# Top-k rounds of the prompt blocks taken together, attention steps two tiles sooner, and the sample's index choice in three parts

## The chip, the cores and the metric

The kernel runs on one core of one Trainium2 chip. The core has five engines that run side by side and meet at semaphores: TensorE (PE) multiplies matrices and transposes, VectorE (DVE) and ScalarE (ACT) work on elements, GpSimd (POOL) does elementwise work and indirect DMAs, SyncE (SP) issues DMAs. The metric is the time of one execution on the device in microseconds (us); less is better.

## What is computed

One inference step of a one-layer decoder, for a prompt of 512 tokens and for 8 sample rows that each extend a cache of 1024 tokens. All data is float32. Cut to what matters here:

```python
mi = mixer_inputs(rms_norm(xp), pos)          # h @ w_in, split into 31 column tiles of 128
h_m = mlstm_prompt(...)                       # 4 heads of 128
# indexer: score = sum_h iw[h] * relu(iq[h] . ik); keep the best keys of each query
def indexer_topk(iq, iw, ik, q_pos, topk):
    s = einsum('bqhd,bld->bqhl', iq, ik)
    score = where(key_pos <= q_pos, einsum('bqh,bqhl->bql', iw, relu(s)), -inf)
    return top_k(score, topk)                 # 128 of up to 512 (prompt), 256 of 1025 (sample)
y_a = sparse_attend(q, k_sel, v_sel)          # 4 heads of 128, softmax over the kept keys
mk, mv = memory_kv(mem_prompt)                # 256 memory tokens
x = finish_layer(x, y_m, y_a, mk, mv, ...)    # w_out, cross-attention, ConvFFN
# the sample: the same; its keys and values are gathered from a paged cache at the kept indices
row = page_table[sel // 128] * 128 + sel % 128
```

## The kernel before

Every product with a weight is made of three float32r products (high and low parts): PE multiplies `whi` and `wlo` with `ahi` and `alo`. ACT casts a weight tile to `whi` (`split_hi`, L2856), POOL subtracts it for `wlo` (L2818), two tiles ahead of PE.

The input projection runs over 31 column tiles: iq, iq, ik with the gates (0 to 2), the query heads aq (3 to 6), the key heads ak (7 to 10), av (11 to 14), and mq, mk, mv, mo (15 to 30). A tile is four quarters of 12 matmuls each (L237). After quarter q of tile n each engine does the steps that the table `HOOKS[(n, q)]` lists, in its own queue: PE, ACT and DVE each walk the same table and wait for one another by semaphores. Every engine is in order, so a step that waits holds all that stands behind it on its engine. ACT does its hooks of quarters 0 to 2 ahead of the cast and the copy of the tile. The steps:

- `gather:c` turns a quarter of the sample's indexer keys (fetched by an indirect DMA that `pool_hooks` issues) on PE, copies them on ACT, and multiplies them with the sample's indexer queries (L387). `sidx` brings the sample's scores into `srow`, 16 rows of 513 (two halves for each of 8 sample rows).
- `idx_score:k` computes the index scores of prompt block k (128 queries, (k+1) * 128 keys): four matmuls (L369), four relus on ACT (L464), weighted sums on DVE (L591, L593). `idx_rounds` and `idx_sel:k` take the best 128 of each row: 16 rounds of `max` (L580) and `match_replace` (L581), and then the bias `selb` (L610).
- `turn:aq0` and so on transposes a head of a tile to token order on PE (L409, the sample's rows L413), ACT copies it to `rw` (L505, L506), DVE sums its squares (L690); `norm` scales it and applies the rotary angles on DVE (L683, L684, L314 to L317); `back` turns it back on PE (L421). `head_s` does it for the sample's rows. ACT's `turn` of a head waits until DVE has finished the head before, since `rw` is used again.
- `rounds:n` takes n rounds of the sample's top 256: `max`, `max_index`, `match_replace` (L634 to L636) on `srow`, 32 rounds in all.
- `att:i` is step i of prompt attention (16 pairs of head and query block): PE turns the probabilities of i-1 (L946), makes the scores of i (L952) and the output of i-2 (L960); DVE scales the probabilities of i-1 (L990) and takes the masked maximum of i (L998); ACT takes the exponentials (L976) and copies (L971, L981).
- `ml_prep` prepares the gates of the mLSTM heads.

What follows the projection is written out in `pe_mixers`, `act_mixers`, `vec_mixers`: the steps of attention that are left (from `ATT_FIRST` on), the split of their output into `ahi` and `alo` (L1491, L1505), the memory tokens (scaled on ACT, L869, turned on PE, L882, split into `hmhi` and `hmlo`, L890 and L897), the end of the sample's index choice (`vec_sidx`: merge of the two halves by a matmul, L642, and then the page lookup, L667 to L677), the row transposes (`pe_satt_rows`, L1013) that release POOL's gather of keys (L1032), and the mLSTM heads (`vec_ml`, from its masked maximum, L1308).

## Time and profile before

| | |
|---|---|
| time, median of 3 runs | 1350.2 us (1338.63 to 1350.8) |
| the profiled execution | 1348.92 us, span 1347.2 us |
| busy: PE, DVE, ACT, POOL | 1149.3, 585.3, 489.5, 398.0 us |
| mean granted clock of TensorE | 0.893 |
| the projection's products end | 396.4 us |
| first masked maximum of the mLSTM heads | 461.3 us |

A row of the profile's timeline gives start, duration, engine, line, operation, output<-input and shape, and in brackets how long the engine had been idle and what released it. Names are the kernel's tiles (PS is PSUM).

### The profile page before, as it was taken

The page shows a single profiled execution, that of the slowest core. Times are in us where ns is not written, and L with a number is a line of the kernel's source. Part 1 is how long each engine was busy: PE and PEld are TensorE (multiplying, and loading weights), DVE is VectorE, ACT ScalarE, POOL GpSimd, SP SyncE. Part 2 cuts the span into 40 slices and gives each one's busy share as a digit, 9 for nine tenths or more (in the row PEclk, how much of TensorE's full clock was granted, in tenths as well). Part 3 has the DMA queues.
Part 4 walks back from the last instruction along what each step waited for, and adds up shares of the span by engine and source line. Part 5 has one row for each costly group of instructions (what it writes and reads, how often), then busy time and mean ns, then how long its engine had stood idle before and what let it go on. Part 6 is the DMA issues. An engine that isn't in the chain of part 4 may idle for free.

```text
span 1347.2 us, 20030 instructions
## 1 busy us (share of the span) xinstructions
PE 1149.3 (85%) x7911; PEld 1009.4 (75%) x7911; DVE 585.3 (43%) x1109; ACT 489.5 (36%) x886; POOL 398.0 (30%) x200
## 2 busy tenths in 40 slices
PE   3788967668785588799887999978999999999998
PEld 3778857567783245678887986633999999998997
DVE  3405475786566566645404135460333333430000
ACT  5232242323244255223223443230445555543112
POOL 2212211112220112364232215430244444443442
PEclk9977778779897577898899999987999999999999
DMA  5223211113130122565171212852232333322222
GB/s 143 63 52 78 63 31 33 40 56 95 32 96 15 39 59 61 164 188 165 56 247 51 62 48 94 297 185 65 63 87 86 92 94 94 93 87 81 86 86 91
DMA packets 165331, 121.82 MB, mean 90 GB/s; under 512 B 7383, under 2 KB 154421, under 8 KB 164974
## 3 DMA queue, kind: packets, MB, share of 16 engines
q1 hardware_dynamic: 149536, 96.35, 23.9%
q10 hardware_dynamic: 12848, 14.08, 3.2%
q0 software_dynamic: 2880, 10.49, 2.9%
q8 instruction: 43, 0.70, 0.2%
q14 instruction: 24, 0.20, 0.0%
HBM read 111.81 MB, written 9.27 MB: 90 GB/s over the span
## 4 chain that ended last, share of the span: by engine, by line
PE 64%; DVE 15%; issue 9%; ACT 7%; DMA 3%; POOL 2%; ACTq 1%; DVEq 0%; SPq 0%; POOLq 0%
PE PS L237 42%; PE PS L1966 3%; PE PS L387 2%; PE PS L911 2%; PE PS L2438 1%; ACT ikc L470 1%; PE PS L1926 1%; PE PS L1912 1%; DMA raw<-in_w_cv 1%; POOL wlo L1674 1%; DVE tk L581 1%; PE PS L952 1%; PE PS L1213 1%; DVE tiny L580 1%; PE PS L1895 1%
## 5 line engine op out<-in xcount | busy, mean ns | idle before, releaser
L1674 POOL TENSOR_TENSOR wlo<-raw,whi 128x1024 fp32r<-128x1024 f32 x84 | 200.9, 2393 | 397.2 <-ACT whi L830 397.2
L237 PE MATMUL PS<-ahi,whi 128*128 128x260 f32 (+1 forms) x1408 | 301.1, 296 | 15.5 <-POOL wlo L2818 9.9
L237 PE MATMUL PS<-alo,whi 128*128 128x260 f32 (+1 forms) x1408 | 292.7, 291 | 0.0
L237 PE MATMUL PS<-ahi,wlo 128*128 128x260 f32 (+1 forms) x1408 | 292.0, 290 | 0.0
L237 PEld LDWEIGHTS PS<-ahi,whi 128*128 128x128 f32 (+1 forms) x1408 | 227.1, 197 | 19.3 <-POOL wlo L2818 10.1
L237 PEld LDWEIGHTS PS<-alo,whi 128*128 128x128 f32 (+1 forms) x1408 | 226.5, 196 | 0.0
L237 PEld LDWEIGHTS PS<-ahi,wlo 128*128 128x128 f32 (+1 forms) x1408 | 226.1, 196 | 0.0
L830 ACT CAST whi<-raw 128x1024 fp32r<-128x1024 f32 x108 | 113.1, 1048 | 308.3 <-PE PS L237 257.2
L2818 POOL TENSOR_TENSOR wlo<-raw,whi 128x1024 fp32r<-128x1024 f32 (+1 forms) x31 | 73.0, 2356 | 293.6 <-ACT whi L2856 293.6
L2565 DVE SCALAR_TENSOR_TENSOR PS<-ub,cw,PS 128x512 f32<-128x512 f32 x44 | 33.2, 755 | 157.5 <-ACT PS L2543 157.5
L237 PE MATMUL PS<-gHi,whi 128*128 128x260 f32 x352 | 71.1, 283 | 0.0
L237 PE MATMUL PS<-gHi,wlo 128*128 128x260 f32 x352 | 70.8, 282 | 0.0
L237 PE MATMUL PS<-gLo,whi 128*128 128x260 f32 x352 | 70.8, 282 | 0.0
L844 POOL TENSOR_TENSOR wlo<-raw,whi 128x1024 fp32r<-128x1024 f32 x18 | 43.2, 2402 | 62.9 <-ACT whi L830 62.7
L2657 DVE TENSOR_TENSOR xT<-xT,PS 128x520 f32 x8 | 5.6, 696 | 122.8 <-PE PS L237 122.8
L2856 ACT CAST whi<-raw 128x1024 fp32r<-128x1024 f32 (+1 forms) x31 | 32.1, 1037 | 61.4 <-PE PS L237 60.7
L237 PEld LDWEIGHTS PS<-gLo,whi 128*128 128x128 f32 x352 | 54.3, 188 | 0.0
L237 PEld LDWEIGHTS PS<-gHi,whi 128*128 128x128 f32 x352 | 54.2, 188 | 0.1
L237 PEld LDWEIGHTS PS<-gHi,wlo 128*128 128x128 f32 x352 | 54.2, 188 | 0.0
L911 PE MATMUL PS<-hmhi,whi 128*128 128x256 f32 x128 | 41.5, 324 | 5.2 <-ACT mk_t L927 2.8
L1032 POOL DMA_INDIRECT skv<-in_cache_k,rowT x16 | 15.4, 962 | 103.1 <-DVE rowT L1020 56.2
L911 PE MATMUL PS<-hmlo,whi 128*128 128x256 f32 x128 | 39.4, 308 | 0.0
(515 smaller groups left out, 1946.8 us busy)
## 6 DMA issues: line engine op xcount, KB each, us to landing
raw<-in_w_up SPq DMA_DIRECT2D x44, 512.0 KB, 3.8
raw<-in_w_in SPq DMA_DIRECT2D x30, 512.0 KB, 3.8
ckv<-in_cache_mem_v SPq DMA_DIRECT2D x8, 1024.0 KB, 5.4
raw<-in_w_down SPq DMA_DIRECT2D x16, 448.0 KB, 3.8
raw<-in_w_ck SPq DMA_DIRECT2D x8, 512.0 KB, 4.5
raw<-in_w_cv SPq DMA_DIRECT2D x8, 512.0 KB, 5.2
raw<-in_w_out SPq DMA_DIRECT2D x8, 512.0 KB, 4.3
ckv<-in_cache_mem_k ACTq DMA_DIRECT2D x4, 1024.0 KB, 8.3
```

Source lines behind the costliest of these rows:

```text
L237: ins = nc.tensor.matmul(out[0:m, half, 0:HALF], w[:, s, k, 0:m], x[:, k0 + k, half * HALF:(half + 1) * HALF], start=(first and k == 0 and ...
L387: m = nc.tensor.matmul(bank[:, j:j + H], ikc[:, p0:p0 + 4, :].rearrange("d a r -> d (a r)"), iqS[:, :, b], start=True, stop=True)
L470: S(nc.scalar.copy(ikc[:, :, g * 8:(g + 1) * 8].rearrange("d q r -> d r q"), bank[0:D_IDX, :].rearrange("d (r q) -> d r q", r=8)), bank_re ...
L830: nc.scalar.copy(whi[:, s], raw[:, s]).then_inc(hi_full[s], 1)
L844: nc.gpsimd.tensor_tensor(wlo[:, s], raw[:, s], whi[:, s].bitcast(F32), ALU.subtract).then_inc(split_full[s], 1)
L911: m = nc.tensor.matmul(PJ[1][:, s, 0:NMEM], w[:, s, k, :], x[:, k, :], start=(k == 0 and j == 0), stop=(k == KT - 1 and j == 2))
L1032: nc.gpsimd.indirect_dma_start(skv[:, b % 2, t, :], None, table, bass.IndirectOffsetOnAxis(ap=rowT[:, t, b:b + 1], axis=0)).then_inc(skv_f ...
L1674: nc.gpsimd.tensor_tensor(wlo[:, s], raw[:, s], whi[:, s].bitcast(F32), ALU.subtract).then_inc(split_full[s], 1)
L1966: m = nc.tensor.matmul(PJ[o][:, half, 0:2 * P], w[:, k, o * P:(o + 1) * P], x[:, 4 * part + k, half * 2 * P:(half + 1) * 2 * P], start=(k ...
L2565: V(v.scalar_tensor_tensor(c, ub[:, s, r, 1:1 + SEQ], cw[:, 1, f:f + 1], c, ALU.mult, ALU.add))
L2818: g.tensor_tensor(wlo[:, s, :, 0:w], raw[:, s, :, 0:w], whi[:, s, :, 0:w].bitcast(F32), ALU.subtract).then_inc(split_full[s], 1)
L2856: a.copy(whi[:, s, :, 0:w], raw[:, s, :, 0:w]).then_inc(hi_full[s], 1)
```

## The change

Three things are changed, without a change in the arithmetic. The scores of prompt blocks 1 to 3 and their rounds move forward, and each block's 16 rounds are taken in one go in `idx_sel`; the second to fourth gathers and `sidx` move forward by one to three quarters. The sample's rounds begin at tile 14 instead of 18 and are all issued inside the projection (32 instead of 25). Attention steps begin at tile 20, quarter 2, instead of tile 22, quarter 2, and follow at three quarters of a tile instead of four, so that 14 of them instead of 9 lie in the projection. `vec_sidx` is cut into a copy of the indices, a merge and a lookup in two pieces, which stand between the attention steps that are left, and the memory tokens and the split of the attention output come behind the row transposes.

```diff
-        ATT_FIRST = 9
+        ATT_FIRST = 14
         for i in range(ATT_FIRST):
-            at((90 + 4 * i) // 4, (90 + 4 * i) % 4, f"att:{i}")
-        for n in range(18, 31):
-            at(n, 1, f"rounds:{1 if n == 18 else 2}")
-        ROUNDS = [1, 1, 1, 1, 1, 1, 1]
+            at((82 + 3 * i) // 4, (82 + 3 * i) % 4, f"att:{i}")
+        for n in range(14, 31):
+            at(n, 1, f"rounds:{1 if n < 16 else 2}")
...
         def vec_idx_sel(dve, qt):
-            vec_idx_rounds(dve, TOPK_P // 8 - idx_now[1])
             n = (qt + 1) * P
             acc = tk[:, qt % 2, 0:n]
+            take_rounds(acc, tiny[:, 24:32], TOPK_P // 8)
...
-        def vec_sidx(dve):
+        def vec_sidx_halves(dve):
+            vec_rounds(dve, TOPK_S // 8 - rounds_done[0])
+            V(nc.vector.tensor_copy(svals[:, 1], sidx[:]), halves_ready)
+
+        def vec_sidx_merge(dve):
...
+        def vec_sidx_lookup(dve, p0, p1):
...
-            for p in range(1, NPG):
+            for p in range(p0, p1):
                 V(v.tensor_scalar(passed, rowf[:], float(PAGE * p), e[:, p:p + 1], ALU.is_ge, ALU.mult))
                 V(v.tensor_tensor(acc, acc, passed, ALU.add))
-            V(v.tensor_copy(rowf[:], acc), rows_found)
+            if p1 == NPG:
+                V(v.tensor_copy(rowf[:], acc), rows_found)
...
-            c = {2: 0, 8: 1, 10: 2, 13: 3}.get(n)
+            c = {2: 0, 8: 1, 10: 2, 12: 3}.get(n)
...
         def pe_mixers(pe):
             for i in range(ATT_FIRST, N_ATT + 2):
                 pe_att(pe, i)
-                if i == ATT_FIRST + 4:
-                    pe_mem_in(pe)
-            pe_sidx_merge(pe)
+                if i == ATT_FIRST:
+                    pe_sidx_merge(pe)
+            pe_mem_in(pe)
             pe_satt_rows(pe)
...
             act_split_att(act)
+            for j in range(4):
+                act_mem_hi(act, j)
...
         def vec_mixers(dve):
+            vec_sidx_halves(dve)
             for i in range(ATT_FIRST, N_ATT + 2):
                 vec_att(dve, i)
-                if i - ATT_FIRST < len(ROUNDS):
-                    vec_rounds(dve, ROUNDS[i - ATT_FIRST])
-                n = i - ATT_FIRST
-                if n in (6, 7):
-                    vec_mem_lo(dve, 2 * n - 12)
-                    vec_mem_lo(dve, 2 * n - 11)
+                if i == ATT_FIRST:
+                    vec_sidx_merge(dve)
+                elif i == ATT_FIRST + 1:
+                    vec_sidx_lookup(dve, 1, 4)
+                elif i == ATT_FIRST + 2:
+                    vec_sidx_lookup(dve, 4, NPG)
+            vec_satt_rows(dve)
             for h in range(H):
                 vec_split_y(dve, alo[:, H + h, 0:SEQ], z_a[:, 2 * H + h, 0:SEQ], ahi[:, H + h, 0:SEQ], h + 1)
-            vec_sidx(dve)
-            vec_satt_rows(dve)
+            for j in range(4):
+                vec_mem_lo(dve, j)
```

Of the table `HOOKS`, the steps that moved, as (tile, quarter): `idx_score` of blocks 1, 2, 3 from (6, 3), (9, 2), (12, 2) to (5, 3), (6, 3), (8, 2); `idx_sel` from (9, 2), (12, 2), (18, 2) to (7, 1), (8, 3), (9, 1); `gather` 1, 2, 3 from (9, 1), (11, 3), (13, 3) to (9, 0), (11, 0), (13, 0), the last ahead of `turn:aq1`; `sidx` from (14, 3) to (14, 0). The changed kernel's line numbers are lower by 3 to 11.

On DVE, around the second key head (tile 17). `rt` is a finished head, `rw` the head in work; in the kernel before, its sum (L690) comes behind rounds of prompt block 3 on `tk`:

```order
L316 TENSOR_TENSOR rt<-rw 128x4x64
L317 TENSOR_TENSOR rt<-rw 128x4x64
L580 MAX tiny<-tk 128x8
L581 MATCH_REPLACE tk<-tiny,tk 128x512
L580 MAX tiny<-tk 128x8
L581 MATCH_REPLACE tk<-tiny,tk 128x512
L690 TENSOR_REDUCE tiny<-rw 128x4
L683 TENSOR_TENSOR rw<-rw,tiny 128x512
```

In the changed kernel, at the same place:

```order
L313 TENSOR_TENSOR rt<-rw 128x4x64
L314 TENSOR_TENSOR rt<-rw 128x4x64
L684 TENSOR_REDUCE tiny<-rw 128x4
L623 MAX svals<-srow 16x8
L624 MAX_INDEX sidx<-svals,srow 16x8
L625 MATCH_REPLACE srow<-svals,srow 16x513
L623 MAX svals<-srow 16x8
L624 MAX_INDEX sidx<-svals,srow 16x8
L625 MATCH_REPLACE srow<-svals,srow 16x513
L677 TENSOR_TENSOR rw<-rw,tiny 128x512
```

The rounds of block 3 are gone from behind the finished head, and two rounds of the sample, on `srow`, stand between the sum of a head and its scaling.

On DVE, behind the projection. Before, the end of the attention steps and the beginning of the index choice; L897 are the memory tokens, L1505 the split of the attention output:

```order
L1000 TENSOR_SCALAR tiny<-tiny 128x1
L634 MAX svals<-srow 16x8
L635 MAX_INDEX sidx<-svals,srow 16x8
L636 MATCH_REPLACE srow<-svals,srow 16x513
L897 SCALAR_TENSOR_TENSOR hmlo<-PS,gains,hmhi 128x256 x4
L989 RECIPROCAL tiny<-tiny 128x1
L990 TENSOR_SCALAR aw<-aw,tiny 128x512
L897 SCALAR_TENSOR_TENSOR hmlo<-PS,gains,hmhi 128x256 x4
L1505 TENSOR_TENSOR alo<-z_a,ahi 128x512 x4
L649 CAST svals<-sidx 16x256
L653 COPY srow<-PS 8x512
L655 TENSOR_TENSOR maskf<-svals,srow 8x256
```

In the changed kernel the copy of the indices (L637) stands ahead of step 14's scaling, and the merge (L643) behind its masked maximum (L990):

```order
L625 MATCH_REPLACE srow<-svals,srow 16x513
L637 CAST svals<-sidx 16x256
L981 RECIPROCAL tiny<-tiny 128x1
L982 TENSOR_SCALAR aw<-aw,tiny 128x256
L990 ISA aw,tiny<-PS,selb 128x384
L990 ISA tiny 128x1
L992 TENSOR_SCALAR tiny<-tiny 128x1
L643 COPY srow<-PS 8x512
L645 TENSOR_TENSOR maskf<-svals,srow 8x256
```

The memory tokens and the split, eight and four instructions, now stand behind the row copies (L1012 to L1016) and ahead of the first instruction of the mLSTM heads (L1300):

```order
L671 COPY rowf<-srow 8x256
L1012 CAST rowT<-PS 128x16
L1013 COPY maskT<-PS 128x16
L1014 TENSOR_TENSOR iwb<-z_a 128x32
L1016 COPY ya_s<-z_a 128x32
L1497 TENSOR_TENSOR alo<-z_a,ahi 128x512 x4
L889 SCALAR_TENSOR_TENSOR hmlo<-PS,gains,hmhi 128x256 x8
L1300 TENSOR_TENSOR md<-mb,posm 128x512
```

On PE, behind the projection. Before, from the memory tokens (L882) on:

```order
L882 MATMUL PS<-ident,mem_in 128x128 x16
L946 MATMUL PS<-ident,aw 128x128 x2
L952 MATMUL PS<-z_a 128x384
L960 MATMUL PS<-aw,av_tok 128x128
L946 MATMUL PS<-ident,aw 128x128 x3
L952 MATMUL PS<-z_a 128x512
L960 MATMUL PS<-aw,av_tok 128x128 x2
L946 MATMUL PS<-ident,aw 128x128 x4
L960 MATMUL PS<-aw,av_tok 128x128 x7
L642 MATMUL PS<-svals,ident 8x512
L1013 MATMUL PS<-ident,rowf 128x8 x2
L1015 MATMUL PS<-ident,maskf 128x8 x2
```

In the changed kernel, from the output of step 12 to the mLSTM rows (L1186):

```order
L952 MATMUL PS<-aw,av_tok 128x128
L631 MATMUL PS<-svals,ident 8x512
L938 MATMUL PS<-ident,aw 128x128 x3
L944 MATMUL PS<-z_a 128x512
L952 MATMUL PS<-aw,av_tok 128x128 x2
L938 MATMUL PS<-ident,aw 128x128 x4
L952 MATMUL PS<-aw,av_tok 128x128 x7
L874 MATMUL PS<-ident,mem_in 128x128 x16
L1005 MATMUL PS<-ident,rowf 128x8 x2
L1007 MATMUL PS<-ident,maskf 128x8 x2
L1186 MATMUL PS<-rows,rowsel 128x512 x2
```

The merge matmul (L631) is behind step 14 and the turning of the memory tokens (L874) behind all steps and ahead of the row transposes (L1005).

## Rows read from the trace of the kernel before

**Rows 1.** Four stretches: length, busy PE, PEld, DVE, ACT, POOL, PEclk, DMA share, GB/s.

```profile
100.00:168.20 68.20, 60.64 (x398) 55.96 (x399) 32.72 (x89) 20.18 (x30) 16.97 (x9) 0.75 0.28 70
168.20:298.20 130.00, 84.58 (x563) 78.52 (x563) 97.09 (x178) 43.40 (x89) 19.32 (x8) 0.78 0.15 39
298.20:396.40 98.20, 85.10 (x652) 81.07 (x651) 64.83 (x165) 32.50 (x67) 21.39 (x9) 0.95 0.25 73
396.40:461.30 64.90, 28.43 (x109) 19.75 (x107) 41.27 (x117) 23.56 (x49) 6.59 (x4) 0.63 0.07 18
```

**Rows 2.** What PE waited for from 168.2 to 298.2: total, times, longest.

```profile
PE PS L421 <- ACT rw L506: 26.7, 4, 16.1
PE PS L413 <- ACT s_tok L511: 6.2, 1, 6.2
```

**Rows 3.** Timeline of PE, tiles 13 to 16.

```profile
201.67 6.99 PE L387 MATMUL PS<-iqS,ikc 64*128 64x4 f32 x32 [1.25 <-ACTq L472]
...
246.63 1.09 PE L421 MATMUL PS<-ident,rt 128*128 128x128 f32 x4 [16.13 <-ACT rw L506]
```

**Rows 4.** Instructions on tile tk: duration min/median/max in ns, first and last start.

```profile
L580 DVE MAX8 tiny<-tk x48: 427/561/696, 104.7 to 275.0; 128x8 f32<-128x256 f32 x16, 128x8 f32<-128x384 f32 x16, 128x8 f32<-128x512 f32 x16
...
L581 DVE MATCH_REPLACE8 tk<-tiny,tk x48: 407/543/677, 105.2 to 275.8; 128x256 f32<-128x256 f32 x16, 128x384 f32<-128x384 f32 x16, 128x512 f32<-128x512 f32 x16
...
L593 DVE SCALAR_TENSOR_TENSOR tk<-tk,iw_tok x9: 483/618/753, 102.7 to 180.6; 128x256 f32<-128x256 f32 x3, 128x384 f32<-128x384 f32 x3, 128x512 f32<-128x512 f32 x3
```

**Rows 5.** Timeline of DVE: two sample rounds in a row.

```profile
380.45 0.68 DVE L634 MAX8 svals<-srow 16x8 f32<-16x513 f32 x1
...
382.74 0.68 DVE L634 MAX8 svals<-srow 16x8 f32<-16x513 f32 x1
```

**Rows 6.** Timeline of ACT: the third relu of block 3.

```profile
179.09 0.60 ACT L464 ACTIVATE tk<-PS 128x512 f32<-128x512 f32 x1 [5.41 <-DVE tk L591]
```

**Rows 7.** Instructions of line L314 on rw, as in rows 4.

```profile
L314 DVE TENSOR_TENSOR rw<-rw,rope_m x16: 424/426/2566, 185.2 to 292.6; 128x256 f32<-128x256 f32 x16
```

**Rows 8.** Timeline of POOL, a weight split in tile 17.

```profile
261.74 2.37 POOL L2818 TENSOR_TENSOR wlo<-raw,whi 128x1024 fp32r<-128x1024 f32 x1 [4.46 <-ACT whi L2856]
```

**Rows 9.** Timeline of PE, late tiles of the projection.

```profile
361.75 0.66 PE L946 MATMUL PS<-ident,aw 128*128 128x128 f32 x4 [4.20 <-DVE aw L990]
...
393.48 0.66 PE L946 MATMUL PS<-ident,aw 128*128 128x128 f32 x4 [0.16 <-DVE aw L990]
...
394.78 0.49 PE L237 MATMUL PS<-ahi,whi 128*128 128x260 f32 x2
```

**Rows 10.** The chain of waits, tile 27: start, us, what.

```profile
366.74 4.30 PE PS L237 x36
```

**Rows 11.** Timeline of DVE behind the projection.

```profile
430.51 0.69 DVE L998 CUSTOM_DVE_ANT_0 aw<-PS,selb 128x512 f32<-128x512 f32 x1 [2.80 <-PE PS L952]
...
433.72 1.66 DVE L897 SCALAR_TENSOR_TENSOR hmlo<-PS,gains,hmhi 128x256 fp32r<-128x256 f32 x4
...
441.43 2.88 DVE L1505 TENSOR_TENSOR alo<-z_a,ahi 128x512 fp32r<-128x512 f32 x4 [3.77 <-ACT ahi L1491]
...
450.40 0.28 DVE L664 TENSOR_SCALAR rowf<-rowf 8x256 f32<-8x256 f32 x1
```

**Rows 12.** Timeline of PE behind the projection.

```profile
420.63 1.93 PE L882 MATMUL PS<-ident,mem_in 128*128 128x128 f32 x16
...
436.02 1.11 PE L946 MATMUL PS<-ident,aw 128*128 128x128 f32 x4 [4.89 <-DVE aw L990]
...
444.67 1.87 PE L642 MATMUL PS<-svals,ident 16*8 16x512 f32 x2 [4.55 <-DVE svals L649]
...
457.96 0.38 PE L1013 MATMUL PS<-ident,rowf 8*128 8x8 f32 x2 [11.42 <-DVE rowf L677]
```

**Rows 13.** Timeline of ACT behind the projection.

```profile
411.08 1.15 ACT L869 ACTIVATE mem_in<-mem_in,mss 128x1024 f32<-128x1024 f32 x1
...
440.16 0.58 ACT L981 COPY z_a<-PS 128x512 f32<-128x512 f32 x1 [2.40 <-PE PS L960]
```

More of the change, by code:

```diff
@@ L275, in vec_norm @@
                                             hi[:, k - 1, 0:width].bitcast(F32), ALU.subtract).then_inc(nlo_ready, 1)
-        HOOKS = {(3, 1): ["misc"], (5, 2): ["idx_back"], (6, 0): ["gather:0"], (6, 3): ["idx_score:1"], (9, 1): ["gather:1"],
[2 rows of a table removed]
+        HOOKS = {(3, 1): ["misc"], (5, 2): ["idx_back"], (5, 3): ["idx_score:1"], (6, 0): ["gather:0"], (6, 3): ["idx_score:2"],
[2 rows of a table added]
                  (19, 1): ["turn:mq0"], (20, 2): ["turn:mq1"], (21, 1): ["turn:mq2"], (21, 2): ["turn:mq3"]}
@@ L594, in vec_idx_score @@
             V(v.tensor_tensor(acc[:, qt * P:n], acc[:, qt * P:n], negm[:], ALU.add))
-            idx_now[:] = [qt, 0]
-        idx_now = [0, 0]
-        def vec_idx_rounds(dve, n):
-            qt, done = idx_now
-            take_rounds(tk[:, qt % 2, 0:(qt + 1) * P], tiny[:, 24:32], n)
-            idx_now[1] = done + n
         def vec_idx_sel(dve, qt):
             v = nc.vector
-            vec_idx_rounds(dve, TOPK_P // 8 - idx_now[1])
             n = (qt + 1) * P
             acc = tk[:, qt % 2, 0:n]
+            take_rounds(acc, tiny[:, 24:32], TOPK_P // 8)
             o = (0, 2, 5)[qt - 1]
@@ L783, in vec_hooks @@
                     vec_ml_prep(dve)
-                elif what == "idx_rounds":
-                    vec_idx_rounds(dve, int(arg))
                 elif what == "idx_sel":
@@ L1533, in act_mixers @@
                     act_mem_scale(act, n - 2)
-                elif n in (5, 6):
-                    act_mem_hi(act, 2 * n - 10)
-                    act_mem_hi(act, 2 * n - 9)
             act_split_att(act)
+            for j in range(4):
+                act_mem_hi(act, j)
             for h in range(H):
```

19 lines of the change are left out of this document (8 added, 11 removed), and 4 rows, old and new, of the table HOOKS.

## Prediction

> **What bounds the kernel now.** I read the stretches first, then the waits of TensorE (PE) in the two poor ones, then the VectorE (DVE) rows behind those waits. The changed steps all lie ahead of 461.3 us; what follows is the same code in the same order and hangs on what precedes it, so time won before that point is taken as kept.
>
> The stretches [rows 1] show three regimes. Up to 168.2 us PE is busy 60.6 of 68.2 us while DVE has work for 32.7 only. From 168.2 to 298.2, the tiles in which the eight query and key heads are normalised, PE is busy 84.6 of 130 us and DVE 97.1: DVE is the bound. From 298.2 to 396.4, the rest of the projection, PE is busy 85.1 of 98.2. From 396.4 to 461.3 there is no product left: PE works 28.4 of 64.9 us, DVE 41.3, each waiting for the other.
>
> In the second stretch PE's largest waits are 26.7 us ahead of turning heads back (L421), 16.1 of them at once, and 6.2 us ahead of a turn [rows 2, 3]. The releaser named is ScalarE (ACT), but ACT copies the next head only when DVE has finished the last, so DVE's queue is what PE waits for. In that queue stand the top-k rounds of prompt blocks 2 and 3.
>
> **The change part by part.** The sum is against the profiled execution, 1348.9 us; it lies 1.3 us under the median of the three runs shown.
>
> *Rounds of the prompt blocks, all ahead of the heads.* For the 512 columns of block 3 a round takes 0.69 us for the maximum and 0.68 for the replacement [rows 4]: 16 rounds are 22.0 us. Six rounds of block 2 (384 columns, 0.56 + 0.54) are 6.6, and block 3's three weighted adds of 0.75 are 2.3. Together 30.9 us of DVE work leave 168.2 to 298.2 and go where DVE has 35.5 us idle [rows 1]. Into the stretch come sample rounds: ten by tile 19 instead of three. One lasts 2.29 us, from the start of one maximum to the next (380.45, 382.74) [rows 5], so seven more are 16.0. Net 14.9 us less on DVE.
>
> Against this stands ACT's order. Block 3's third relu on ACT waits for the weighted product of the first on DVE (5.4 us in the trace) [rows 6]. In the changed order that DVE instruction stands behind the 16 rounds of block 1, and ACT's cast of the weights of tile 10 and its copies for the second gather behind that relu. Following the queues from 100 us on, I get block 1's rounds finished some 7 us after ACT has reached that relu; PE, one quarter of a tile and part of another later, waits about 4.5. That lies ahead of tile 12 and is paid for by block 3's scoring being gone from tile 12. I find DVE through the rounds of block 3 near 172 us and PE at the first head near the same time, so the first head starts without delay. The bounds of this meeting are 0 and 10 us late.
>
> The fourth gather moves from behind the second head's step (13, 3) to before its turn (13, 0). Its score matmuls alone are 7.0 us of PE [rows 3]; for that long DVE has nothing to do but the head already done. I take 2 us as lost, since the wait at (13, 1) of before is shorter by as much; bounds 0 and 7. So the first term is **-13 us**, bounds -18 and 0.
>
> Two-tensor instructions of DVE in the heads stretch from 0.43 to 2.57 us where a POOL split starts under them [rows 7, 8]; four of the eight heads of the trace met one, and I keep four. The Trainium skill, "SBUF — State Buffer", section "SBUF: two separate sides", says that a DVE instruction with two inputs in SBUF and a GpSimd instruction lock each other out for a whole instruction. By that rule the rounds, with one input, gave some splits a place where they cost nothing, and fewer rounds stand between the heads now. The trace agrees: no round is longer than its kind [rows 4].
>
> *Steps 0 to 13 inside the projection, three quarters of a tile apart instead of four.* Five more steps fall between products. One costs PE 1.30 us where DVE is in time (393.48 to 394.78) [rows 9]: +6.5. What is new is the spacing. Step i+1 needs the probabilities of step i, which DVE scales; where a pair of rounds lies between, DVE is ready 1.0 (maximum) + 4.6 (pair) + 0.6 (scale) = 6.2 us after the scores. Three quarters are 36 matmuls, 4.3 us [rows 10]. Nine of the thirteen gaps hold a pair of rounds. In three of them a turn of mk, with its own wait, fills the difference; one holds the gate preparation, with the 4.2 us wait that before has too [rows 9]; five are left (ahead of steps 4, 7, 10, 11, 12) at 1.0 to 1.9 us, together 7. In the stretch full of waits PE was granted 0.78 of its clock, in the next one 0.95 [rows 1]; for slower matmuls behind the new waits I add 3. So **+17 us** for the second term. Bounds: +6.5 if hooks fill every gap, +27.5 if all five wait the 4.2 us of the row.
>
> *The tail.* Before, 64.9 us from the end of the last product to the first masked maximum of the mLSTM heads [rows 1]. After, counted from the end of the last product (us, running sum):
> - DVE still has step 13's pair of rounds, of which some 1.6 us remain, then the index copy and the scaling: 2.6.
> - Step 14, transposes and scores about 1.2 us at the projection's clock, maximum and its scale 0.9: 4.7.
> - Merge matmul 1.9 and the comparison up to the clipping, 444.67 to 450.68 [rows 11, 12], 6.0 us: 10.7. The exponential of step 14 is hidden behind it.
> - Scaling 0.6, step 15's transposes and scores 2.8 [rows 11], maximum 0.9: 15.0.
> - Page lookup, from there to the row transposes at 457.96 [rows 12], 7.2 us in two parts with step 15's scaling of 0.7 after the first. PE's and ACT's last pieces start after the first 3.6 + 0.7: 19.3. The second 3.6 runs beside them.
> - From step 15's transposes to the copied output, 436.02 to 440.74 [rows 12, 13], 4.7: 24.0. ACT then scales the second half of the memory tokens, 1.2 [rows 13]: 25.2. PE turns them, 1.9 [rows 12]: 27.1. Only then the row transposes, 0.6: 27.7.
> - DVE: four short row copies 1.0, the split of the attention output 2.9 [rows 11], the low parts of the memory tokens, twice 1.66 [rows 11]: 34.9. Then comes the masked maximum.
>
> So 35 instead of 64.9: **-30 us**. What is uncovered by the change is the memory-token chain, 1.2 + 1.9 + 3.3 us and the split of 2.9, which stood beside attention steps; it is in the sum. Bounds: -36 (the split and the low parts beside ACT and PE) and -20 (each PE piece at the lower clock, 1.2 GHz, and ACT's casts late).
>
> PE's product for the sample's first key rows, ahead of the first mLSTM product, then falls in that wait instead of behind it; I count **-1**. The key gather on POOL starts 7 us ahead of the masked maximum instead of 2, with nothing waiting for it. The earlier index gathers and the memory-token load on SP cost nothing: their queues are ahead of their users in the trace.
>
> Sum: -13 + 17 - 30 - 1 = -27, so 1348.9 - 27 = **1322 us**.
>
> **The rivals.**
> - *DVE takes back what it gave.* If the heads win nothing (0 instead of -13): 1335. The same comes out if the five gaps wait 4.2 us each, and both together 1345. For it: DVE's queue is the bound there and ten sample rounds now stand between a head's sum and its scaling, each a delay of the next head. Against: the count of DVE work falls by 14.9 us. A milder form: all eight heads instead of four meet a POOL split, 4 x 2.1 = +8: 1330. That is the rule of the Trainium skill's page named above at its worst.
> - *Slower.* DVE falls so far behind when step 0 comes that each of the thirteen gaps waits 4.2 us: 55 instead of the 10 taken: -27 + 45 = +18, 1367. It decides from the point where DVE's work in a tile, a pair of rounds 4.6 and 1.33 steps of some 2.4, 7.8 us, passes PE's, 5.8 of products, 1.33 x 1.3 and about 1.2 of turns, 8.7. The 0.9 us between is thin, but a backlog shrinks with every tile, and PE waiting lengthens its side.
> - *The tail doesn't shrink as said*: the four steps left and the memory tokens run one after another through three engines, and the tail wins 10 instead of 30: 1342.
>
> **How the numbers follow.** Forecast, 1312 to 1332: 0.62, in which the split variant has 0.1. More gain than that (tail -36, no new waits): 0.08. DVE takes back, 1333 to 1345: 0.16. Tail short, about 1342: 0.08. Slower: 0.06. A measurement of this kernel tells about 1% from no change, 1336.7 and under against the median. Of the 0.24 in the two middle rivals some 0.09 lies under that: faster 0.79, same 0.15, slower 0.06. The range 1309 to 1341 leaves out some 0.2: the slower case, the far ends of the two rivals, and a gain of more than 40.
>
> **What would show it.** PE's wait of 16.1 us is below 12; the last head is turned back near 284 instead of 297; the projection ends within 8 us of 396, with attention waits of 1 to 2 us at five places; from its end to the masked maximum 35 us. Rounds of block 3 end by 175. I am wrong if ACT is held at the third relu of block 3 for more than 10 us, if PE waits over 3 us at most of steps 4 to 13, or if the memory tokens are turned more than 30 us after the last product.

## The result, and the profile after

The changed kernel takes 1334.5 us (median of 17 executions, 1331.5 to 1341.2), the kernel before 1346.2 (17 executions, 1334.6 to 1350.8): a ratio of 0.9932, 95% interval 0.9915 to 0.9949. The forecast was 1322 in a range of 1309 to 1341. The time lies in the range and the sign was right, but the gain is 9 to 12 us where 27 were worked out. The profiled execution took 1337.24 us, its span is 1335.5.

A tile of the projection is 48 products on L237, so the ends of the tiles can be counted off in PE's timeline. Counted so, an end lies 0.2 to 1.3 us behind the tile's last product, tile 19's some 1 us in every trace; a difference of two traces is good to some 0.3 us. That cuts the two traces at the same places:

| us from the start | before | after | won or lost in the stretch |
|---|---|---|---|
| end of tile 12 | 176.7 | 181.1 | +4.4 |
| end of tile 19 | 289.4 | 283.8 | -10.0 |
| last product of the projection | 396.5 | 415.2 | +24.3 |
| first masked maximum | 461.3 | 453.9 | -26.1 |
| end of the span | 1347.2 | 1335.5 | -4.3 |

The sum of the last column is -11.7. Put beside the terms: the heads gave -5.6 up to tile 19's end where -13 stood in the sum, the projection cost 24.3 instead of 17, the tail gave 26.1 instead of 30, and 4.3 came behind, where 1 had been counted. Each of the three large terms is inside its bounds, and all three are off to the same side.

The busy times after, in the stretches of [rows 1] cut at the same events (the first head's copy, the last head turned back, the last product, the first masked maximum); the columns are length, PE, PEld, DVE, ACT, POOL, granted clock, DMA share, GB/s:

```profile
100.00:176.40 76.40, 66.83 (x432) 61.23 (x431) 66.17 (x157) 22.11 (x30) 15.13 (x9) 0.77 0.23 56
176.40:291.90 115.50, 81.24 (x557) 77.91 (x556) 86.16 (x141) 41.22 (x85) 20.84 (x9) 0.80 0.18 48
291.90:415.10 123.20, 100.28 (x699) 93.21 (x698) 69.96 (x184) 38.84 (x84) 21.80 (x9) 0.89 0.20 59
415.10:453.90 38.80, 19.86 (x64) 12.48 (x63) 23.80 (x65) 17.68 (x33) 8.89 (x6) 0.64 0.17 48
```

DVE was filled ahead of the heads as foreseen (66.2 us of work instead of 32.7 in a stretch 8 us longer). In the heads DVE's work fell by 11 us, from 97.1 to 86.2, but its busy share is 75% in both kernels: a quarter of the time it waits. It isn't a full queue that sets the pace there.

What PE waited for in the stretch of the heads, which answers to [rows 2] (total, times, longest):

```profile
PE PS L418 <- ACT rw L503: 19.6, 5, 8.2
PE PS L410 <- ACT s_tok L508: 4.9, 1, 4.9
```

The wait of 16.1 us of [rows 3] is gone, as predicted (8.2, bound 12); three of 3.2 to 4.2 us stand beside it. One head after the other now looks like this in the timeline of all engines (start, duration, engine, line, operation, in brackets the idle time before):

```profile
237.26 0.69 DVE L684 TENSOR_REDUCE tiny<-rw 128x4 f32<-128x512 f32 x1 [1.82 <-ACTq L510]
237.98 0.68 DVE L623 MAX8 svals<-srow 16x8 f32<-16x513 f32 x1
...
239.01 0.30 ACT L486 ACTIVATE tiny<-tiny,epsc 128x4 f32<-128x4 f32 x1
239.34 0.21 ACT L487 ACTIVATE tiny<-tiny 128x4 f32<-128x4 f32 x1
...
242.54 0.69 DVE L677 TENSOR_TENSOR rw<-rw,tiny 128x512 f32<-128x512 f32 x1
...
244.20 2.46 POOL L2811 TENSOR_TENSOR wlo<-raw,whi 128x1024 fp32r<-128x1024 f32 x1 [15.21 <-ACT whi L2849]
...
244.45 2.50 DVE L312 TENSOR_TENSOR rw<-rw,rope_m 128x256 f32<-128x256 f32 x1
...
248.36 0.42 DVE L314 TENSOR_TENSOR rt<-rw 128x256 f32<-128x256 f32 x1
...
248.82 0.60 ACT L502 ACTIVATE rw<-PS 128x512 f32<-128x512 f32 x1 [4.21 <-DVE rt L314]
249.45 0.58 ACT L503 COPY rw<-PS 128x512 f32<-128x512 f32 x1
250.18 1.08 PE L418 MATMUL PS<-ident,rt 128*128 128x128 f32 x4 [3.80 <-ACT rw L503]
250.47 0.69 DVE L684 TENSOR_REDUCE tiny<-rw 128x4 f32<-128x512 f32 x1 [1.68 <-ACTq L510]
```

Read from sum to sum, 237.26 to 250.47, this is a circle of 13.2 us: sum 0.7, two sample rounds 4.6, scaling and rotary 6.2 (of them 2.1 the stretch under POOL's split), ACT's two copies of the next head 1.7, in which DVE idles, and the next sum. Of what the circle needs, only ACT's two short instructions on the sum (L486, L487) lie under something else, the rounds. The sample's rounds stand inside the circle, and PE's turning back hangs on it.

PE's waits from the last head to the last product; before, one step waited 4.2 us for its probabilities [rows 9] and none for a bank:

```profile
PE PS L938 <- DVE aw L982: 7.6, 4, 3.5
PE PS L410 <- ACT mk_tok L503: 7.0, 4, 1.8
PE PS L938 <- ACT mv_tok L503: 3.7, 2, 1.8
PE PS L410 <- ACT sv L508: 1.9, 1, 1.9
```

The two of these that the kernel before has as well, from 298.2 to 396.4:

```profile
PE PS L413 <- ACT mk_tok L506: 7.0, 4, 1.8
PE PS L946 <- DVE aw L990: 4.4, 2, 4.2
```

The waits ahead of steps 4, 7, 8, 10, 11 and 12 in the changed kernel:

```profile
331.00 0.66 PE L938 MATMUL PS<-ident,aw 128*128 128x128 f32 x4 [0.55 <-DVE aw L982]
...
355.48 0.52 PE L938 MATMUL PS<-ident,aw 128*128 128x128 f32 x3 [1.84 <-ACT mv_tok L503]
...
372.26 1.12 PE L938 MATMUL PS<-ident,aw 128*128 128x128 f32 x4 [3.54 <-DVE aw L982]
...
389.32 0.44 PE L938 MATMUL PS<-ident,aw 128*128 128x128 f32 x2 [1.93 <-DVE aw L982]
...
397.22 0.52 PE L938 MATMUL PS<-ident,aw 128*128 128x128 f32 x3 [1.84 <-ACT mv_tok L503]
...
404.96 0.66 PE L938 MATMUL PS<-ident,aw 128*128 128x128 f32 x4 [1.61 <-DVE aw L982]
```

The tail, in the timelines of PE and DVE, answers to [rows 11, 12]:

```profile
417.26 2.13 DVE L982 TENSOR_SCALAR aw<-aw,tiny 128x256 f32<-128x256 f32 x1
...
428.96 0.90 PE L938 MATMUL PS<-ident,aw 128*128 128x128 f32 x3 [4.84 <-DVE aw L982]
...
436.98 1.12 PE L938 MATMUL PS<-ident,aw 128*128 128x128 f32 x4 [4.56 <-DVE aw L982]
...
443.00 3.54 PE L874 MATMUL PS<-ident,mem_in 128*128 128x128 f32 x16 [1.91 <-ACT mem_in L861]
...
447.85 2.87 DVE L1497 TENSOR_TENSOR alo<-z_a,ahi 128x512 fp32r<-128x512 f32 x4
450.75 3.23 DVE L889 SCALAR_TENSOR_TENSOR hmlo<-PS,gains,hmhi 128x256 fp32r<-128x256 f32 x8
453.90 0.68 DVE L1300 TENSOR_TENSOR md<-mb,posm 128x512 f32<-128x512 f32 x1
```

The memory tokens are uncovered at the end, as the sum had it, though at 3.5 us on PE instead of 1.9, since PE was granted 0.64 of its clock here; and PE waits 4.8 and 4.6 us ahead of the two last steps while the page lookup runs.

### The profile page after: what moved, and what is told of

It is laid out like the page before. It is cut to its first block, busy times and chain, and to the rows that moved or that the text cites. A ratio compares the mean times of both kernels' runs of the same rounds, so it can differ in the third digit from the quotient of the medians.

```text
span 1335.5 us, 20030 instructions
## 1 busy us (share of the span) xinstructions
PE 1156.1 (87%) x7911; PEld 1017.1 (76%) x7911; DVE 598.8 (45%) x1109; ACT 489.7 (37%) x886; POOL 398.2 (30%) x200
## 3 DMA queue, kind: packets, MB, share of 16 engines
q1 hardware_dynamic: 149536, 96.35, 24.2%
## 4 chain that ended last, share of the span: by engine, by line
PE 49%; issue 8%; DVE 6%; ACT 3%; DMA 2%; POOL 1%; ACTq 0%; SPq 0%; DVEq 0%; POOLq 0%
PE PS L237 32%; PE PS L1959 3%; PE PS L903 2%; PE PS L2431 1%; PE PS L1919 1%; PE PS L1905 1%; DMA raw<-in_w_cv 1%; POOL wlo L1667 1%; PE PS L1205 1%; PE PS L1888 1%; PE PS L1215 1%; PE PS L1374 1%; DMA ckv<-in_cache_mem_v 1%; PE PS L1247 1%; PE PS L1217 1%
## 5 line engine op out<-in xcount | busy, mean ns | idle before, releaser
L237 PE MATMUL PS<-ahi,whi 128*128 128x260 f32 (+1 forms) x1408 | 303.6, 298 | 15.5 <-POOL wlo L2811 9.9
L237 PE MATMUL PS<-ahi,wlo 128*128 128x260 f32 (+1 forms) x1408 | 294.1, 292 | 0.0
L237 PE MATMUL PS<-alo,whi 128*128 128x260 f32 (+1 forms) x1408 | 294.1, 292 | 0.0
L237 PEld LDWEIGHTS PS<-ahi,whi 128*128 128x128 f32 (+1 forms) x1408 | 230.2, 199 | 18.8 <-POOL wlo L2811 10.1
L237 PEld LDWEIGHTS PS<-alo,whi 128*128 128x128 f32 (+1 forms) x1408 | 228.2, 198 | 0.0
L237 PEld LDWEIGHTS PS<-ahi,wlo 128*128 128x128 f32 (+1 forms) x1408 | 227.9, 198 | 0.0
L237 PE MATMUL PS<-gHi,whi 128*128 128x260 f32 x352 | 71.1, 283 | 0.0
L237 PE MATMUL PS<-gHi,wlo 128*128 128x260 f32 x352 | 70.8, 282 | 0.0
L237 PE MATMUL PS<-gLo,whi 128*128 128x260 f32 x352 | 70.7, 282 | 0.0
L237 PEld LDWEIGHTS PS<-gLo,whi 128*128 128x128 f32 x352 | 54.3, 188 | 0.0
L237 PEld LDWEIGHTS PS<-gHi,whi 128*128 128x128 f32 x352 | 54.2, 188 | 0.1
L237 PEld LDWEIGHTS PS<-gHi,wlo 128*128 128x128 f32 x352 | 54.2, 188 | 0.0
L903 PE MATMUL PS<-hmhi,wlo 128*128 128x256 f32 x128 | 39.4, 308 | 0.0
```

The costliest lines, as they stand in the source:

```text
L237: ins = nc.tensor.matmul(out[0:m, half, 0:HALF], w[:, s, k, 0:m], x[:, k0 + k, half * HALF:(half + 1) * HALF], start=(first and k == 0 and ...
L903: m = nc.tensor.matmul(PJ[1][:, s, 0:NMEM], w[:, s, k, :], x[:, k, :], start=(k == 0 and j == 0), stop=(k == KT - 1 and j == 2))
```

## The experiments

Twelve kernels, all made from the changed kernel, called the base below. Ratios are against the kernel before, run beside each on the same chip; the base stands at 0.9932 in this measure. The base ran 17 times, rounds_20 and gather3_late eight times, best3 six, att3_10 twice, the others four times; the last three columns are from one profile of each.

| kernel | median us | ratio, 95% interval | tile 19 ends | last product | masked maximum |
|---|---|---|---|---|---|
| base (the change) | 1334.5 | 0.9932 (0.9915 to 0.9949) | 283.8 | 415.2 | 453.9 |
| rounds_split | 1328.4 | 0.9877 (0.9846 to 0.9908) | 273.4 | 405.6 | 444.4 |
| rounds_20 | 1334.7 | 0.9919 (0.9887 to 0.9951) | 267.7 | 397.5 | 457.6 |
| dve_split | 1320.5 | 0.9823 (0.9790 to 0.9857) | 269.8 | 401.3 | 440.0 |
| gather3_late | 1337.5 | 0.9961 (0.9925 to 0.9997) | 285.0 | 415.1 | 453.8 |
| att4 | 1327.6 | 0.9874 (0.9841 to 0.9907) | 284.1 | 397.4 | 448.1 |
| att3_10 | 1329.6 | 0.9893 (0.9833 to 0.9952) | 281.6 | 401.7 | 451.3 |
| att_before | 1322.9 | 0.9846 (0.9787 to 0.9905) | 283.0 | 390.2 | 442.9 |
| mem_early | 1324.9 | 0.9847 (0.9817 to 0.9877) | 284.2 | 415.3 | 447.7 |
| combo1 | 1306.9 | 0.9730 (0.9667 to 0.9793) | 269.4 | 382.5 | 425.8 |
| best1 | 1305.1 | 0.9715 (0.9661 to 0.9768) | 270.4 | 377.2 | 423.7 |
| best2 | 1304.3 | 0.9709 (0.9662 to 0.9757) | 264.2 | 379.6 | 426.4 |
| best3 | 1300.9 | 0.9672 (0.9633 to 0.9711) | 270.8 | 375.2 | 422.2 |

### The heads: is it the amount of DVE work, or a chain?

**rounds_split.**

```diff
         for n in range(14, 31):
-            at(n, 1, f"rounds:{1 if n < 16 else 2}")
+            if 16 <= n < 20:
+                HOOKS[(n, 0)].insert(0, "rounds:1")
+            at(n, 1, f"rounds:{1 if n < 20 else 2}")
```

> Of the two sample rounds in tiles 16 to 19 one stands ahead of the head's sum on DVE, the other behind it as in the changed kernel. Theory: the eight heads are a chain of latencies (finished head, ACT's two copies of the next, DVE's sum, rounds, scaling, rotary), in which DVE idles 1.7 us during ACT's copies; one round fits into that idle time, so four heads are 1.7 us shorter each: tile 19 ends near 277 instead of 283.8, and the time is about 1328 where the changed kernel has 1334.5. Rival: the amount of DVE work sets the pace; no work is taken away, tile 19 ends at 284 and the time stays within 2 us of 1334.5.

Measured: tile 19 ends at 273.4, 10.4 us sooner, with the same instructions on DVE, one round of each pair in another place; 1328.4 us. DVE's timeline, with the round now ahead of the sum:

```profile
243.72 0.68 DVE L625 MAX8 svals<-srow 16x8 f32<-16x513 f32 x1
...
246.22 0.69 DVE L686 TENSOR_REDUCE tiny<-rw 128x4 f32<-128x512 f32 x1 [0.25 <-ACTq L512]
```

Not all of the 10.4 is the order: seven heads have an instruction stretched by a POOL split here where all eight of the base have one, and that is 2.0 us. Some 8 are left. The rival falls: the instructions on DVE are the same and the pace isn't.

**rounds_20.**

```diff
-        for n in range(14, 31):
-            at(n, 1, f"rounds:{1 if n < 16 else 2}")
+        for n in range(20, 31):
+            at(n, 1, "rounds:2")
```

> No sample rounds in tiles 14 to 19; two a tile from 20 on as in the changed kernel, and the ten that are left, 23 us, in one go behind the projection. Theory (the heads are a chain of latencies and the rounds stand in it, only the 1 us of ACT's scaling beneath them being free): tile 19 ends 10 x 2.29 - 6 x 1 = 17 us sooner, at 267, and the time is 1334.5 - 17 + 23 = 1340. Rival (the amount of DVE work sets the pace): 23 us sooner, 261. Rival (PE's own work and waits set it): 284, and the time 1357.

Measured: tile 19 ends at 267.7, 16.1 us sooner, against the 17 of the chain, the 23 of the amount and the 0 of PE. But only six heads have a stretched instruction here, two fewer than in the base, which is 4.1 us; so the ten rounds alone (three of them stood in the heads before, too) cost some 12 us there, 1.2 each of their 2.29, and that the sum came so near to 17 is in part chance. Behind the projection they cost 21.3 (a tail of 60.1 instead of 38.8), so that the masked maximum comes 3.7 us later than in the base. The time, 1334.7, is 5 under the expectation by what came behind that maximum.

**dve_split.** The low parts of the weights of tiles 14 to 21 are made on DVE:

```diff
+        def vec_wlo(dve, n):
+            s, u = uses(n)
+            dve.wait_ge(hi_full[s], u + 1)
+            nc.vector.tensor_tensor(wlo[:, s], raw[:, s], whi[:, s].bitcast(F32), ALU.subtract).then_inc(split_full[s], 1)
...
+        DVE_WLO = range(14, 22)
+
         def vec_hooks(dve, n, q):
+            if q == 0 and n + 1 in DVE_WLO:
+                vec_wlo(dve, n + 1)
...
-                pool.wait_ge(hi_full[s], u + 1)
...
+                if n not in DVE_WLO:
+                    pool.wait_ge(hi_full[s], u + 1)
...
```

> The low parts of the weights of tiles 14 to 21 are made by DVE instead of POOL, ahead of the next head's sum, where DVE idles during ACT's copies. Theory: a POOL split under a head's two-tensor instructions costs the chain 2.05 us a head, eight times; DVE's own split of about 1.4 us lies in idle time, so tile 19 ends near 270 instead of 283.8 and the time is about 1322. Rival 1, the amount of DVE work sets the pace: 16.4 us of stretched instructions go and 11.2 us of splits come, tile 19 ends near 279. Rival 2, the stretched instructions lie in slack: tile 19 ends at 284 or later and the time is 1335 or more.

Measured: tile 19 ends at 269.8, 14.0 us sooner; 1320.5 us. DVE's timeline over one head:

```profile
241.45 1.22 DVE L764 TENSOR_TENSOR wlo<-raw,whi 128x1024 fp32r<-128x1024 f32 x1
243.03 0.69 DVE L684 TENSOR_REDUCE tiny<-rw 128x4 f32<-128x512 f32 x1 [0.35 <-ACTq L510]
...
248.32 0.69 DVE L677 TENSOR_TENSOR rw<-rw,tiny 128x512 f32<-128x512 f32 x1
...
252.07 0.42 DVE L314 TENSOR_TENSOR rt<-rw 128x256 f32<-128x256 f32 x1
```

The circle is 11.1 us (from 241.42, the end of one head, to 252.49) instead of 13.3. The split of 1.22 us fills the idle time ahead of the sum, and no instruction of a head is stretched any more. In the base all eight heads have one of 2.1 to 2.6 us, in the kernel before five of eight.

**gather3_late.** The gather of tile 13 and `sidx` at their places of before, the sample's rounds from tile 15 on, two each.

```diff
-                 (11, 0): ["gather:2"], (13, 0): ["gather:3"], (14, 0): ["sidx"], (26, 0): ["ml_prep"],
+                 (11, 0): ["gather:2"], (13, 3): ["gather:3"], (14, 3): ["sidx"], (26, 0): ["ml_prep"],
...
-        for n in range(14, 31):
-            at(n, 1, f"rounds:{1 if n < 16 else 2}")
+        for n in range(15, 31):
+            at(n, 1, "rounds:2")
...
-            c = {2: 0, 8: 1, 10: 2, 12: 3}.get(n)
+            c = {2: 0, 8: 1, 10: 2, 13: 3}.get(n)
```

> The fourth gather and the bringing of the sample's scores stay where the kernel before has them (tile 13, quarter 3, and tile 14, quarter 3), and the sample's rounds begin at tile 15 with two. Theory: the 10 us that DVE waits between the first and the second head of the changed kernel move behind the second head; tile 19 ends within 3 us of 283.8 and the time is 1332 to 1338. Rival: the move of the gather is what cost the expected gain: tile 19 ends at 277 or sooner, the time is 1328.

Measured: 285.0 and 1337.5: the theory's side. Between the first and the second head of the base DVE waits 8.7 us (up to 194.83) for the scores of the gather; in this kernel it waits 9.5 (up to 205.61) behind the second head. The move of the gather is not where the gain went.

### The projection and the tail: what does an attention step cost on either side?

**att4.**

```diff
-        ATT_FIRST = 14
+        ATT_FIRST = 10
...
-            at((82 + 3 * i) // 4, (82 + 3 * i) % 4, f"att:{i}")
+            at((82 + 4 * i) // 4, (82 + 4 * i) % 4, f"att:{i}")
```

> The attention steps of the changed kernel follow at four quarters of a tile instead of three, from the same tile 20, quarter 2; ten instead of fourteen lie in the projection. Theory: three quarters are too short for DVE's chain and make PE wait, at the steps and at the turns they collide with, and lower its clock: the stretch from tile 19's end to the last product falls from 131 to about 111, while four more steps of some 6 us behind it lengthen the tail from 39 to 63: about 1339. Rival: a step costs its own work wherever it stands and the spacing nothing: the stretch falls by 8 only, the time is about 1350.

Measured: the stretch from tile 19's end to the last product is 113.3, as the theory had it, but the tail is 50.7 and not 63, so the time is 1327.6, under the base instead of over it. Four steps more in the tail cost 11.9 us, 3.0 each, and save 18 in the projection.

**att3_10.** `ATT_FIRST = 10` alone, at three quarters.

> Ten attention steps in the projection, as in att4, but three quarters of a tile apart as in the changed kernel. Theory (the spacing costs, by waits for DVE and for banks that the turns use, and by the clock behind them): the stretch from tile 19's end to the last product is 122 to 126 us where att4 has 113.3, the tail 51, the time about 1338. Rival (what costs is that more steps stand in the projection, at any spacing): the stretch is 113 to 116 and the time 1328.

Measured: the stretch is 120.1 us, between the two expectations, with a tail of 49.7; counted from tile 20's end it is 103.6 where att4 has 99.0 and the base 117.1. So of the 18 us between the base and att4, 4.6 to 6.8 are the narrower spacing of the first ten steps, and the rest, 11 to 14, is that steps 10 to 13 stand in the projection at all, some 3 us each. In the tail these four cost 10.9 (49.7 against 38.8), 2.7 each, nearly the same. Neither theory alone was right.

**att_before.**

```diff
-        ATT_FIRST = 14
+        ATT_FIRST = 9
...
-            at((82 + 3 * i) // 4, (82 + 3 * i) % 4, f"att:{i}")
+            at((90 + 4 * i) // 4, (90 + 4 * i) % 4, f"att:{i}")
```

> Attention steps as in the kernel before (nine in the projection, four quarters apart, from tile 22, quarter 2), everything else as in the changed kernel. Theory: with the page lookup and the merge beside them, the steps behind the projection are cheap, 2.9 us each by the step from fourteen to ten; starting two tiles sooner is worth nothing, and only the spacing costs: the last product ends near 395, the tail is about 54 us, the time 1328, 6 less than the changed kernel. Rival: a step left for the tail costs its 6 us of the kernel before: tail 57 or more and the time 1332 to 1336.

Measured: 1322.9 us, 11.6 less than the base. This undoes the second of the change's three parts and keeps the other two. Its stretches from the last head to the last product and from there to the masked maximum:

```profile
291.00:390.20 99.20, 85.90 (x656) 81.92 (x657) 65.96 (x168) 32.69 (x68) 21.41 (x9) 0.95 0.25 73
390.20:442.90 52.70, 27.99 (x112) 19.13 (x110) 28.33 (x81) 23.95 (x50) 8.98 (x6) 0.74 0.13 36
```

Five steps fewer in the projection, with the later start and the wider spacing, save 24.2 us there (131.4 in the base, 107.2 here, from tile 19's end); five more in the tail cost 14.0 (52.8 against 38.8), 2.8 each. The rival falls.

The 24.2 are not the price of five steps. From tile 19's end to the masked maximum the base takes 170.1 us, att3_10 169.7, att4 164.0 and att_before 159.9. So taking steps 10 to 13 out of the projection wins 0.4 us, four quarters instead of three 5.7, and starting two tiles later, with one step less, 4.1. That an earlier start is worth nothing, as the expectation had it, doesn't hold: it costs. Why it does wasn't tried.

The kernel before had nine steps in the projection too and a tail of 64.9. The 12 us between it and this one are the new order of the tail together with the seven sample rounds that left it; they weren't tried apart.

**mem_early.**

```diff
                 if i == ATT_FIRST:
                     pe_sidx_merge(pe)
-            pe_mem_in(pe)
+                if i == ATT_FIRST + 1:
+                    pe_mem_in(pe)
...
-                n = i - ATT_FIRST
-                if n < 2:
-                    act_mem_square(act, n)
-                elif n < 4:
-                    act_mem_scale(act, n - 2)
+                if i == ATT_FIRST:
+                    for t in range(2):
+                        act_mem_square(act, t)
+                    for t in range(2):
+                        act_mem_scale(act, t)
+                if i == ATT_FIRST + 1:
+                    for j in range(4):
+                        act_mem_hi(act, j)
...
             act_split_att(act)
-            for j in range(4):
-                act_mem_hi(act, j)
...
+            for j in range(4):
+                vec_mem_lo(dve, j)
             vec_satt_rows(dve)
...
-            for j in range(4):
-                vec_mem_lo(dve, j)
```

> Behind the projection the memory tokens are scaled on ACT behind step 14, turned on PE behind step 15, cast on ACT ahead of step 16, and their low parts stand on DVE behind the page lookup, all in time in which these engines idle in the changed kernel. Theory: the 1.9 us wait and 3.5 us of turning on PE and the 3.2 us on DVE ahead of the first masked maximum leave the path: the stretch from the last product to that maximum falls from 39.0 to about 32.5, the time to about 1328. Rival: the steps are delayed by what is put between them, as in the kernel before; the stretch stays at 37 to 40 and the time at 1334.

Measured: the stretch is 32.4 us, 1324.9 us in all. PE's and DVE's timelines:

```profile
432.41 2.12 PE L874 MATMUL PS<-ident,mem_in 128*128 128x128 f32 x16
437.17 0.66 PE L938 MATMUL PS<-ident,aw 128*128 128x128 f32 x4 [2.65 <-DVE aw L982]
...
440.76 3.23 DVE L889 SCALAR_TENSOR_TENSOR hmlo<-PS,gains,hmhi 128x256 fp32r<-128x256 f32 x8
...
447.72 0.69 DVE L1300 TENSOR_TENSOR md<-mb,posm 128x512 f32<-128x512 f32 x1
```

PE turns the tokens in the wait ahead of the last step, which shrinks from 4.56 to 2.65 and starts no later (437.17 with the projection's end 0.2 later). The work wasn't in the way of the steps.

### Together

**combo1** is mem_early, dve_split and att4; **best1** is mem_early, dve_split and att_before.

> The edits of mem_early, dve_split and att4 together in the changed kernel. Each alone gave 9.6, 14.0 and 6.9 us against its 1334.5. Theory: they act in three different stretches, heads, projection and tail, and add up: about 1304, tile 19 ends at 270, the last product at 383, the first masked maximum at about 427. Rival: the longer tail of att4 has already taken in the time that mem_early wins, and its gain is gone: about 1312.

> The edits of att_before, mem_early and dve_split together in the changed kernel. Theory (three different stretches): tile 19 ends at 270, the last product at 376, the tail is about 46 us, the time 1322.9 - 14 - 6 = about 1303. Rival (the tail with seven steps has no idle time for the memory tokens): the tail stays at 52 and the time is 1309.

Measured: 1306.9 and 1305.1. Most of each gain adds up; combo1 has its tile 19, last product and masked maximum within 1.3 us of the theory. best1's tail is 46.5, as expected.

**best2** is best1 with another table of rounds:

```diff
-            at(n, 1, f"rounds:{1 if n < 16 else 2}")
+            at(n, 1, f"rounds:{1 if n < 20 else 4 if n < 22 else 2}")
```

> As best1, with one sample round instead of two in tiles 16 to 19 and four instead of two in tiles 20 and 21, which have no attention step. Theory (the heads are a chain in which the rounds stand, and DVE has slack in tiles 20 and 21): four heads are 2.3 us shorter, tile 19 ends at 261, and the time is 8 to 9 us under best1, about 1294. Rival (with the locks gone PE's own work sets the pace of the heads): within 3 us of best1.

Measured: 1304.3, no difference, but not for the rival's reason. Tile 19 ends 6.2 us sooner than in best1, tile 21 9.6, and one wait of 9.7 us at the end of tile 22 gives all of it back. PE's, DVE's and ACT's timelines there:

```profile
296.81 0.29 DVE L999 CUSTOM_DVE_ANT_0 aw<-PS,negm 128x128 f32<-128x128 f32 x1
...
297.39 0.40 ACT L977 ACTIVATE aw<-aw,tiny 128x128 f32<-128x128 f32 x1 [13.19 <-DVE tiny L1001]
...
299.99 0.38 PE L410 MATMUL PS<-ident,z_m 128*8 128x128 f32 x1 [9.68 <-ACT mk_tok L503]
```

Ten rounds stand in one row on DVE (273.98 to 296.81), the maximum of step 0 behind them, ACT's exponential behind that, ACT's copy of a turn behind the exponential, and PE behind the copy. DVE had no slack of that size in tiles 20 and 21.

**best3** is best1 with rounds_split, and with the split of the attention output behind the mLSTM heads.

> As best1, with the two sample rounds of tiles 16 to 19 split around the head's sum as in rounds_split, and the split of the attention output on DVE behind the four mLSTM heads instead of ahead of them. Theory (both stand in chains): beside DVE's own split of 1.2 us a round ahead of the sum overfills the 2 us of ACT's copies by 1.5, so 0.8 us a head is won, 3 in all; the 2.9 us ahead of the first masked maximum go; together 6, about 1299. Rival (what is won is given back to PE's own work and to the mLSTM heads): 1303 to 1306.

Measured: 1300.9 (1294.5 to 1305.3), the fastest of all, 44 us under the kernel before. Tile 20 ends 2.0 us sooner than in best1. The tail isn't shorter (47.0 against 46.5): the maximum waits 2.5 us for ACT instead. What is left of the 4 us between the two came behind the tail and is within the scatter of either kernel.

## Why the prediction was wrong

**The first term, -13, came out at -5.6: +4.4 up to tile 12's end, -10.0 from there to tile 19's. Its failed steps are "so the first head starts without delay", "I keep four", and the ground of the count, "DVE is the bound".**

*The first head's start.* At tile 12's end PE is 4.4 us late, where the sum put nothing: the wait of 4.5 us was said to be paid for by block 3's scoring being gone from tile 12. The likeness of the two numbers is chance. ACT was held at the third relu 4.9 us and not 7, and PE waited 1.4 us for it. From tile 4's end to tile 12's PE's waits grew by 1.0 us only; its busy time grew by 3.0 (98.9 against 95.8, 626 instructions in both), at 0.75 instead of 0.77 of the clock. PE turned the first head at 175.8 where 172 was worked out, and the rounds of block 3 ended at 176.2 (by 175, it said). Why the clock was lower in that stretch wasn't tried.

*The heads.* I took DVE as the bound of the heads because it was the busiest engine, and counted its work: "Net 14.9 us less on DVE". Its busy share was 97.1 of 130 us, and the missing 33 were the sign that I passed over: the heads are a circle through DVE, ACT and PE, and an instruction costs up to its length where it stands in the circle and nothing where it fills an idle time. The prompt rounds stood behind the finished head, in part beside ACT's copies; the sample's rounds stand between sum and scaling. rounds_split shows it with no work removed (some 8 us by the order alone), and in rounds_20 ten rounds cost some 12 us where their work is 22.9; the seven that came in are then about 8, an estimate by that price, and not 16.0. What the going of the prompt rounds won by itself wasn't tried. That the heads gave 10.0, near the 13 of the count, is luck: errors of several us stand against each other in it.

One of them is the step "four of the eight heads of the trace met one, and I keep four". It was five, and after the change eight. I had it as a variant at +8; three more heads at 2.1 us are 6, and dve_split shows what all eight cost: 14. The Trainium skill, "SBUF — State Buffer", section "SBUF: two separate sides", says that whichever of the two instructions starts first holds the pair of ports for its whole length and the other blocks; the trace agrees (POOL's split from 244.20 to 246.66, DVE's rotary from 244.45 to 246.95), and here the rule spoke against the change: in each of the eight heads a scaling or a rotary of DVE starts under a split, as that rule would have it at its worst.

The last head is turned back at 290.8, not near 284.

**The second term, +17, came out at +24.3.** The five waits were sized rightly: ahead of steps 4, 7, 10, 11 and 12 PE waits 7.8 us where 7 was said, though at steps 7 and 11 the last to come is ACT's copy of a turn of mv and not DVE; the 3.5 ahead of step 8 is the gate preparation's, which was there before (4.2). What the sum doesn't name is 1.9 us at a turn of mq; in all, PE's waits grew by 9.3 us from tile 19's end to the last product. The steps and the clock were too small. Five steps were put at 1.30 us each from one row; PE's busy time rose by 15.0 us in the stretch, of which L237 has 4.3 more (116.4 against 112.1, the same products at 0.88 instead of 0.94 of the clock) and the steps most of the rest, about 2 us a step. The clock was put at 3. Steps at the second quarter only, in att_before, have neither the wait for mv nor that for mq. The projection, foreseen within 8 us of 396, ends at 415.

**The third term, -30, came out at -26.1.** The order of events was as the sum has it. It was mis-sized by the clock, 0.64 in this stretch, and by POOL's split under the scaling of step 13 (2.13 us, where the scaling at 428.49 takes 0.42). What was missed is larger than the error: the sum itself listed the turning (1.9) and the low parts (3.3) as uncovered, and PE stands idle for 4.8 and 4.6 us ahead of the last steps. mem_early puts the turning there and wins 6.4 in the tail.

**The second and third terms were one trade, and I never set its price.** As it was made, it cost 24.2 us in the projection and saved 14.0 in the tail (att_before): a loss of 10 in the profile and of 11.6 in the medians. The place of a step is not what was lost, since four steps inside or outside at the same spacing differ by 0.4 us; the spacing took 5.7 and the earlier start 4.1. The chain of 64.9 us behind the projection looked like nine steps at 6 to 7 us; in the new order, with the lookup between them, a step is worth less than half of that. I credited the whole 30 to the tail and didn't ask how much of it would have come with the steps left as they were: 12.

**Time won ahead of 461.3 was taken as kept.** It was, and 4.3 us more came. The code behind the masked maximum, the same in all but best3, takes 874 to 886 us in the fourteen traces here. The second and third mLSTM heads last 17.1 to 17.3 us in most of them and up to 20.7 in four; the stretch of the third in the kernel before, and of the second in att_before (length, PE busy, granted clock, DMA share, GB/s):

```profile
496.00:516.70 20.70, 19.89 (x50) 0.66 0.20 54
```

```profile
459.00:476.10 17.10, 16.49 (x51) 0.80 0.24 66
```

The lower level of the clock (1.2 GHz) fills more of one head than of the other. It isn't the whole difference: the second head of the kernel before lasts 19.5 us at 0.82. What makes the heads longer in some traces wasn't tried, so that part stays open.

Of the rivals, "DVE takes back what it gave" is nearest to what happened. It said 1335 for no gain in the heads, or else for waits of 4.2 us at all five gaps. That 1334.5 was measured is chance: the heads and what precedes them gave 5.6 of the 13, and the five waits were not longer than said. Its sum is also uneven: with the 3 us for the clock, the five long waits give 1335, but both together then 1348 and not 1345. None of the three signs of being wrong came (4.9 us at the third relu, one step over 3 us, the tokens turned 27.8 us behind the last product); what told against the forecast were the last head at 290.8 and the end of the projection at 415.

## What to carry to other kernels

A busiest engine at 75% was not the bound here; follow one period of the loop from an event to the same event again, write down who waits in it, and price an edit by whether it stands inside or fills a gap. Where work can be moved across a boundary, price it on both sides before moving it, with the spacing and the start that the move brings: an attention step cost about 3 us hidden between products and 2.7 left outside, and the narrower spacing and the earlier start cost 10 more. And where a table moves small work about, look for where it piles up: ten rounds in a row gave back in one wait what they had won in six tiles.
